# Loading a decoder layer's weights with two transfers under way from the first entry on, out of entries that lie side by side in HBM, with the norm of x by tokens and vs in column halves

## The chip, the cores and the metric

The program runs on 8 cores of one Trainium2 chip, each with its own copy of the inputs in HBM. A core has TensorE (PE) for matmuls, VectorE (DVE), ScalarE (ACT) and GpSimd (POOL) for the rest, SyncE (SP), which here only issues DMAs, and 16 DMA engines that move data between HBM and its SBUF. The metric is the device time of the slowest core in microseconds.

## What is computed

One layer of a decoder and a last norm, in float32, over 512 tokens of width 1024. Cut to what matters here:

```python
def rms_norm(x, g):
    y = x * lax.rsqrt(jnp.mean(x * x, axis=-1, keepdims=True) + EPS)
    return y * g
c_act = jax.nn.silu(c)
mod = c_act @ w_mod[l] + b_mod[l]                      # 6 vectors of 1024
h = rms_norm(x, g_mix) * (1 + scale_m) + shift_m
q, k, v, u, vs, gate_a, gate_s = split(h @ w_in)
y_attn = moba_attention(q, k, v) @ w_attn_br
y_sgu = spatial_gating(gelu(u), gelu(vs), g_sgu, w_sgu_s, b_sgu_s) @ w_sgu_br
merged = sigmoid(gate_a) * y_attn + sigmoid(gate_s) * y_sgu
x = x + gate_m * (merged @ w_out)
h = rms_norm(x, g_ffn) * (1 + scale_f) + shift_f
act, lin = split(causal_dwconv(h @ w_up, w_conv, b_conv))   # D_FF = 2816
x = x + gate_f * ((silu(act) * lin) @ w_down)
return rms_norm(x, g_final)
```

Inside `spatial_gating`, vs is normed over its 512 channels and then mixed over the tokens of a chunk of 128.

## The kernel before

Each core computes 64 of the 512 tokens to the end. Keys and values need all 512 tokens, vs a window of 192, everything else the core's 64 and two before them (ROWS = 66). x comes transposed, channels on partitions, its tokens turned so that the core's window stands first.

All weights pass once through a ring in SBUF (`ring`, SLOTS = 16 slots). `STREAM` lists in what order: 118 tiles of 128x1024 floats (`("tile", t)`) and 48 rows of w_mod (`("mod", m)`), two to an entry. An entry is 1 MB, 8 KB for each partition; there are 83. On SP `load(entry)` first waits until both things that lay in the slot 16 entries ago are used (`mod_used`, `tile_done`), then until entry - UNDER_WAY has landed (UNDER_WAY = 5, and 2 for the last END = 6 entries), and issues the transfer. The last two entries go in two halves each. Before the stream SP issues c, x in four pieces and `cols` (biases, gains, conv taps); before entry 18, three small loads (`w_near`, `w_far`, `few`). In HBM `stream` is laid out by partitions: partition, entry, 8 KB.

The rows of w_mod are not multiplied on PE. DVE multiplies each with silu(c) and sums (`sum_mods`, L466, one per row, in place in the ring). The mods 0 to 15 make shift and scale of the first norm; `early_mod(k)` takes the two for chunk k. The later ones lie between the tiles and are taken in their order, 12 of them right behind the first 16.

The norm of x, ahead of everything: ACT squares the even chunks of x (L345), DVE the odd ones (L488) and adds them up (L490, L493); PE multiplies with a matrix of ones, which sums over partitions and spreads the sum to all of them (L699); ACT takes the root (L352) and DVE the reciprocal (L498), all over 128x512. Then for each chunk k DVE multiplies with it (L501), ACT applies gain and shift (L357), and PE adds the chunk's part to k and v of all tokens (L710, L714).

Then come q (L672, the helper for all products that are by outputs, two halves of 64 columns at a time), vs by tokens (the window's first 128 tokens into bank 4, L733; the 64 others into 64 partitions of bank 5, L734), u, the two gates with attention and the mixing of vs between them, the branches, the output, the second norm, and the feed-forward part: per group of 256 channels four tiles up (L672), conv on ACT and DVE (L415, L624), and two groups later two tiles down (L855). The last four tiles down are taken in column parts (L888), and the last norm follows.

Between the tiles of u and of the gates stands the norm of vs: ACT gelu (L367, L368), DVE sums of squares (L530), mean (L532), root on ACT (L372), DVE reciprocal (L537) and product (L539).

## Time and profile before

| | us |
|---|---|
| median of 2 runs | 290.92 (290.73 to 291.11) |
| the profiled execution | 291.34 |
| its span on the slowest core (core 5) | 289.6 |
| spans of the eight cores | 284.8 to 289.6 |
| PE busy | 232.3 (80%) |
| PE weight loads busy | 156.0 (54%) |
| DVE busy | 127.2 (44%) |
| ACT busy | 61.4 (21%) |
| POOL busy | 13.0 (4%) |
| read from HBM on this core | 89.58 MB, 310 GB/s over the span |

The page is of one execution on the slowest of the cores. Busy time of PE is modelled for the ends of matmuls, so a busy PE is not PE at its peak. The chain of work is followed back from the last instruction, at each step to what released it. "issue" is time in which an engine waited for nothing that the profile shows. The execution is 1.7 us longer than the span.

### The profile page before, as it was taken

The page shows a single profiled execution, that of the slowest core. Times are in us where ns is not written, and L with a number is a line of the kernel's source. Part 1 is how long each engine was busy: PE and PEld are TensorE (multiplying, and loading weights), DVE is VectorE, ACT ScalarE, POOL GpSimd, SP SyncE. Part 2 cuts the span into 40 slices and gives each one's busy share as a digit, 9 for nine tenths or more (in the row PEclk, how much of TensorE's full clock was granted, in tenths as well). Part 3 has the DMA queues.
Part 4 walks back from the last instruction along what each step waited for, and adds up shares of the span by engine and source line. Part 5 has one row for each costly group of instructions (what it writes and reads, how often), then busy time and mean ns, then how long its engine had stood idle before and what let it go on. Part 6 is the DMA issues. An engine that isn't in the chain of part 4 may idle for free.

```text
span 289.6 us, 7191 instructions; the slowest of 8 cores (284.8 to 289.6 us)
## 1 busy us (share of the span) xinstructions
PE 232.3 (80%) x3194; PEld 156.0 (54%) x3194; DVE 127.2 (44%) x334; ACT 61.4 (21%) x144; POOL 13.0 (4%) x29
## 2 busy tenths in 40 slices
PE   5225999999999996998875885888697887787874
PEld 1002444444462266687775785876574566465643
DVE  0789344357993427546712113256532210222053
ACT  1532111111302025302420112132202220123042
POOL 0120000000000000000140000000060000000000
PEclk9999999999999997999979685888778888887787
DMA  6999999999999999999999999999999999948981
GB/s 132 315 333 343 329 342 326 334 333 278 359 319 333 351 321 333 332 330 329 336 335 327 330 313 337 342 322 332 330 337 333 328 341 334 334 175 295 279 303 38
DMA packets 13444, 90.30 MB, mean 312 GB/s; under 512 B 1507, under 2 KB 1891, under 8 KB 3046
## 3 DMA queue, kind: packets, MB, share of 16 engines
q1 hardware_dynamic: 13270, 89.75, 93.5%
q8 instruction: 25, 0.41, 0.5%
q10 hardware_dynamic: 144, 0.10, 0.1%
q14 instruction: 5, 0.04, 0.0%
HBM read 89.58 MB, written 0.26 MB: 310 GB/s over the span
## 4 chain that ended last, share of the span: by engine, by line
DMA 90%; DVE 4%; PE 3%; SPq 1%; issue 1%; ACT 0%; DVEq 0%
DMA ring<-stream 90%; DVE ring L466 3%; PE bank L888 1%; PE bank L855 1%; PE bank L672 1%; SPq L276 1%; SPq L287 0%; DVE h L501 0%; SPq L296 0%; ACT v L446 0%; PE bank L894 0%; PE bank L847 0%; ACT vs_squares L440 0%; SPq L284 0%; SPq L293 0%
## 5 line engine op out<-in xcount | busy, mean ns | idle before, releaser
L672 PE MATMUL bank<-h,ring 128*64 128x66 f32 x2176 | 83.6, 241 | 16.7 <-issue 8.7
L672 PEld LDWEIGHTS bank<-h,ring 128*64 128x64 f32 x2176 | 79.0, 153 | 26.2 <-issue 20.5
L466 DVE CUSTOM_DVE_ANT_0 ring<-ring,c_act 128x1024 f32<-128x1024 f32 x48 | 56.7, 1220 | 30.9 <-DMA ring<-stream 30.9
L624 DVE SCALAR_TENSOR_TENSOR conv<-bank,cols,conv 128x64 f32<-128x64 f32 x88 | 18.9, 278 | 70.6 <-ACT conv L415 70.2
L710 PE MATMUL bank<-h,ring 128*128 128x512 f32 x64 | 30.3, 617 | 6.3 <-ACT h L357 6.3
L855 PE MATMUL bank<-ring,glu 128*64 128x512 f32 x72 | 23.5, 782 | 11.5 <-DMA ring<-stream 11.5
L415 ACT ACTIVATE conv<-bank,cols 128x64 f32<-128x64 f32 x44 | 14.2, 403 | 79.2 <-PE bank L672 79.2
L714 PE MATMUL bank<-ring,h 128*128 128x512 f32 x64 | 28.8, 592 | 0.0
L710 PEld LDWEIGHTS bank<-h,ring 128*128 128x128 f32 x64 | 12.6, 200 | 23.5 <-issue 23.3
L714 PEld LDWEIGHTS bank<-ring,h 128*128 128x128 f32 x64 | 12.2, 190 | 15.3 <-issue 15.3
L855 PEld LDWEIGHTS bank<-ring,glu 128*64 128x64 f32 x72 | 6.3, 168 | 19.4 <-issue 19.4
L357 ACT ACTIVATE h<-h,mod,gain 128x512 f32<-128x512 f32 x8 | 6.5, 813 | 45.0 <-DVE h L501 45.0
L672 PE MATMUL bank<-merged,ring 128*64 128x66 f32 x256 | 11.0, 260 | 3.3 <-issue 2.8
L672 PEld LDWEIGHTS bank<-merged,ring 128*64 128x64 f32 x256 | 10.4, 173 | 3.8 <-issue 3.1
L338 POOL TENSOR_SCALAR kT<-ident,cols 128x128 f32<-128x128 f32 x8 | 4.7, 602 | 127.3 <-DVE gain L476 127.3
L549 DVE CUSTOM_DVE_ANT_0 probs<-bank,mask 66x512 f32<-66x512 f32 x8 | 5.2, 682 | 9.6 <-PE bank L690 9.6
L733 PE MATMUL bank<-ring,h 128*128 128x512 f32 x16 | 9.0, 645 | 0.0
L734 PE MATMUL bank<-ring,h 128*64 128x512 f32 x16 | 8.6, 618 | 0.0
L380 ACT COPY probsT<-bank 128x264 f32<-128x264 f32 x8 | 2.6, 382 | 23.7 <-PE bank L690 23.7
L672 PE MATMUL bank<-u,ring 128*64 128x66 f32 x128 | 6.2, 255 | 1.8 <-issue 1.8
L338 POOL TENSOR_SCALAR kT<-ident,mod 128x128 f32<-128x128 f32 x8 | 4.7, 603 | 64.1 <-DVE mod L472 64.1
L596 DVE SCALAR_TENSOR_TENSOR own<-bank,mod,own 128x66 f32<-128x66 f32 x8 | 2.3, 286 | 11.2 <-PE bank L672 11.2
(126 smaller groups left out, 186.7 us busy)
## 6 DMA issues: line engine op xcount, KB each, us to landing
ring<-stream SPq DMA_DIRECT2D x81, 1024.0 KB, 15.9
h<-xT SPq DMA_DIRECT2D x4, 512.0 KB, 8.4
ring<-stream SPq DMA_DIRECT2D x4, 512.0 KB, 5.5
out<-v SPq DMA_DIRECT2D x1, 160.0 KB, 1.9
spatial<-w_near SPq DMA_DIRECT2D x1, 148.5 KB, 15.3
spatial<-w_far SPq DMA_DIRECT2D x1, 148.5 KB, 17.9
cols<-columns SPq DMA_DIRECT2D x1, 136.0 KB, 10.1
out<-v ACTq DMA_DIRECT2D x1, 96.0 KB, 2.1
```

What stands on the lines that cost most here:

```text
L338: pool.tensor_scalar(diagonal[:, of * KC + c], ident[:], source[:, at + c:at + c + 1], None, ALU.mult) \
L357: act.activation(h[:, k], h[:, k], ACT.Identity, scale=gain[:, 0, k:k + 1], bias=mod[:, SHIFT_M + k:SHIFT_M + k + 1]).then_inc(h_ready, 1)
L415: act.activation(conv[:, g % 3, j], turned(UP_BANKS[g % 4])[:, j, HALO:], ACT.Identity, scale=cols[:, C_WCONV + 2 * 2 * FC + at:C_WCONV + ...
L466: dve.tensor_tensor_reduce(w, w, c_act[:], 1.0, 0.0, ALU.mult, ALU.add, mod_sum[:, MODS[i]:MODS[i] + 1]) \
L549: dve.tensor_tensor_reduce(probs[:, e], bank[e][:ROWS], mask[:], -1.0, -MASKED, ALU.add, ALU.min, small[:ROWS, 8 + e:9 + e]).then_inc(scor ...
L624: ins = dve.scalar_tensor_tensor(out=conv[:, g % 3, j], in0=turned(UP_BANKS[g % 4])[:, j, tap:tap + OWN], scalar=cols[:, at:at + 1], in1=c ...
L672: ins = pe.matmul(to[at], w[:, at], moving, start=first, stop=last)
L710: ins = pe.matmul(bank[c][:], w[:, c * P:(c + 1) * P], h[:, k], start=k == 0, stop=k == KC - 1)
L714: ins = pe.matmul(bank[4 + n][:], h[:, k, n * P:(n + 1) * P], w[:, N:], start=k == 0, stop=k == KC - 1)
L733: pe.matmul(bank[4][:], h[:, k, :P], w, start=k == 0, stop=k == KC - 1)
L734: ins = pe.matmul(bank[5][:LATER], h[:, k, P:WINDOW], w, start=k == 0, stop=k == KC - 1)
L855: ins = pe.matmul(bank[DOWN_BANK][OWN * e:OWN * (e + 1)], glu[:, f], tile_at(t)[:, e * N:(e + 1) * N], start=f == 0, stop=f == FC - 2 * LA ...
```

## The change

Four things are changed.

- SP keeps two entries under way from the first one on: entry e is issued when entry e - 2 has landed. The first entry goes in two halves with a semaphore each (`landed[0]`, `second_landed`).
- `stream` lies in HBM by entries: an entry is one piece of 1 MB, in it four blocks of 32 rows of 8 KB. Row n of block m goes to partition 4n + m.
- The norm of x is taken by tokens. PE sums the squares of each chunk into one column for each 128 tokens, the squares being what is loaded as weights and a column of ones what is streamed; root and reciprocal run over 128x4 numbers; ACT and DVE multiply the identity with them to four diagonals, and PE spreads these with a matrix of ones to 128x512, which ACT copies. silu(c) moves ahead, behind the first square.
- The 64 later tokens of vs stand in bank 5 as two column halves, one in each half of the partitions (128x256 and not 64x512). Gelu, squares, product and the spatial weights (`w_far`) follow; the two half sums are added by a matmul with `pair`.

```diff
-UNDER_WAY = 5
-
-END, UNDER_WAY_AT_END = 6, 2
+UNDER_WAY = 2
...
+QUAD = 4
...
+SUM_BANKS, RSTD_BANK = (0, 3, 4, 5), 7
...
+        diagonals = vs_squares[:, 0]
+
+        def rstd_by_tokens(n):
+
+            return diagonals[:, n * P:(n + 1) * P]
...
+            if PLACE[what] == 1:
+
+                engine.wait_ge(second_landed, 16)
...
-                done = entry - (UNDER_WAY if entry < len(STREAM) // PAIR - END else UNDER_WAY_AT_END)
-                if done >= 0:
-                    sp.wait_ge(landed[done % SLOTS], 16 * (done // SLOTS + 1))
+                if entry >= UNDER_WAY:
+                    sp.wait_ge(landed[(entry - UNDER_WAY) % SLOTS], 16 * ((entry - UNDER_WAY) // SLOTS + 1))
                 slot = entry % SLOTS
-                if entry < LAST_ENTRY:
-                    sp.dma_start(ring[:, slot], stream[:, entry]).then_inc(landed[slot], 16)
+                if not entry:
+                    for n, signal in enumerate((landed[slot], second_landed)):
+                        part = slice(n * TILE, (n + 1) * TILE)
+                        sp.dma_start(ring[:, slot, part], stream[entry, :, :, part].rearrange("m n f -> n m f")).then_inc(signal, 16)
+                elif entry < LAST_ENTRY:
+                    sp.dma_start(ring[:, slot], stream[entry].rearrange("m n f -> n m f")).then_inc(landed[slot], 16)
                 else:
                     for n in range(PAIR):
                         part = slice(n * TILE, (n + 1) * TILE)
-                        sp.dma_start(ring[:, slot, part], stream[:, entry, part]).then_inc(last_landed[PAIR * (entry - LAST_ENTRY) + n], 16)
+                        sp.dma_start(ring[:, slot, part], stream[entry, :, :, part].rearrange("m n f -> n m f")).then_inc(last_landed[PAIR * (entry - LAST_ENTRY) + n], 16)
...
-                    sp.dma_start(spatial[:LATER, 1], w_far).then_inc(sgu_landed, 16)
+                    sp.dma_start(spatial[:, 1, :GROUPS // 2 + 1], w_far).then_inc(sgu_landed, 16)
...
             for k in range(0, KC, 2):
                 act.wait_ge(x_landed[k // 2], 16)
                 act.activation(square(k), h[:, k], ACT.Square).then_inc(squared, 1)
-                if k >= WC:
-                    n = (k - WC) // 2
-                    act.wait_ge(c_spread, n + 1)
-                    act.activation(c_act[:, n * N:(n + 1) * N], bank[1 + n][:], ACT.Silu).then_inc(c_ready, 1)
-            act.wait_ge(squares_summed, 1)
-            act.wait_ge(consts_built, 1)
-            act.activation(rstd[:], bank[0][:], ACT.Sqrt, scale=1.0 / D_MODEL, bias=eps[:]).then_inc(root_ready, 1)
+                if not k:
+                    for n in range(2):
+                        act.wait_ge(c_spread, n + 1)
+                        act.activation(c_act[:, n * N:(n + 1) * N], bank[1 + n][:], ACT.Silu).then_inc(c_ready, 1)
+                if k == 2:
+                    load_root()
+            for n in range(TT):
+                act.wait_ge(squares_summed, n + 1)
+                act.activation(small[:, n:n + 1], bank[SUM_BANKS[n]][:, :1], ACT.Sqrt, scale=1.0 / D_MODEL, bias=eps[:]).then_inc(root_ready, 1)
+            act.wait_ge(rstd_found, 1)
+            for n in (0, 1):
+                act.activation(rstd_by_tokens(n), ident[:], ACT.Copy, scale=small[:, TT + n:TT + n + 1]).then_inc(rstd_diagonal[0], 1)
+            act.wait_ge(rstd_spread, 2)
+            act.copy(rstd[:], bank[RSTD_BANK][:]).then_inc(rstd_saved, 1)
...
-            act.activation(vs[:LATER, 1], bank[5][:LATER], ACT.Gelu_apprx_tanh).then_inc(vs_ready, 1)
+            act.activation(vs[:, 1, :WIDTH // 2], bank[5][:, :WIDTH // 2], ACT.Gelu_apprx_tanh).then_inc(vs_ready, 1)
             wait_tiles(act, T_GATES)
             act.activation(u[:], turned(6), ACT.Gelu_apprx_tanh).then_inc(u_ready, 1)
-            act.wait_ge(vs_mean_ready, 1)
+            act.wait_ge(vs_mean_ready, 2)
...
-                then(dve.tensor_tensor(square(k + 1), h[:, k + 1], h[:, k + 1], ALU.mult))
-                dve.wait_ge(squared, pair + 1)
-                ins = dve.tensor_tensor(square(k), square(k), square(k + 1), ALU.add)
-                if pair % 2:
-                    then(ins)
-                    dve.tensor_tensor(square(k - 2), square(k - 2), square(k), ALU.add).then_inc(summed_four, 1)
+                dve.tensor_tensor(square(k + 1), h[:, k + 1], h[:, k + 1], ALU.mult).then_inc(squared_too, 1)
+            dve.wait_ge(consts_built, 3)
+            dve.wait_ge(root_ready, TT)
+            dve.reciprocal(small[:, TT:2 * TT], small[:, :TT]).then_inc(rstd_found, 1)
+            dve.wait_ge(rstd_found, 1)
+            for n in (2, 3):
+                dve.tensor_scalar(rstd_by_tokens(n), ident[:], small[:, TT + n:TT + n + 1], None, ALU.mult).then_inc(rstd_diagonal[1], 1)
             dve.wait_ge(c_ready, 2)
             dve.wait_ge(cols_landed, 16)
             early_mod(0)
-            dve.wait_ge(root_ready, 1)
-            then(dve.reciprocal(rstd[:], rstd[:]))
             dve.wait_ge(own_saved, 1)
+            dve.wait_ge(rstd_saved, 1)
...
-                then(dve.memset(small[:, 0:2], 1.0))
-                for n, rows in enumerate((P, LATER)):
+                for n, width in enumerate((WIDTH, WIDTH // 2)):
                     dve.wait_ge(vs_ready, n + 1)
-                    then(dve.tensor_tensor_reduce(vs_squares[:rows, n], vs[:rows, n], vs[:rows, n], 1.0, 0.0,
-                                                  ALU.mult, ALU.add, small[:rows, n:n + 1]))
-                dve.tensor_scalar(small[:, 2:4], small[:, 0:2], 1.0 / WIDTH, EPS, ALU.mult, ALU.add) \
-                    .then_inc(vs_mean_ready, 1)
+                    part = vs[:, n, :width]
+                    dve.tensor_tensor_reduce(vs_squares[:, n, :width], part, part, 1.0, 0.0, ALU.mult, ALU.add, small[:, n:n + 1]) \
+                        .then_inc(vs_summed, 1)
+                dve.wait_ge(vs_summed, 2)
+
+                dve.wait_ge(vs_paired, 1)
+                for n, total in enumerate((small[:, :1], bank[5][:, :1])):
+                    dve.tensor_scalar(small[:, 2 + n:3 + n], total, 1.0 / WIDTH, EPS, ALU.mult, ALU.add).then_inc(vs_mean_ready, 1)
...
+            for k in range(KC):
+                pe.wait_ge(squared_too if k % 2 else squared, k // 2 + 1)
+                for n in range(TT):
+                    ins = halves(bank[SUM_BANKS[n]][:, :1], square(k)[:, n * P:(n + 1) * P], ones[:, :1], k == 0, k == KC - 1)
+                    if k == KC - 1:
+                        ins.then_inc(squares_summed, 1)
             for n in range(2):
-                pe.wait_ge(summed_four, n + 1)
-                ins = pe.matmul(bank[0][:], ones[:], square(4 * n), start=n == 0, stop=n == 1)
-            ins.then_inc(squares_summed, 1)
+                pe.wait_ge(rstd_diagonal[n], 2)
+                pe.matmul(bank[RSTD_BANK][:, n * N // 2:(n + 1) * N // 2], ones[:], diagonals[:, n * N // 2:(n + 1) * N // 2],
+                          start=True, stop=True).then_inc(rstd_spread, 1)
             pe.wait_ge(c_ready, 2)
-            pe.wait_ge(root_ready, 1)
...
-                    ins = pe.matmul(bank[5][:LATER], h[:, k, P:WINDOW], w, start=k == 0, stop=k == KC - 1)
+                    for e in range(2):
+                        ins = pe.matmul(bank[5][LATER * e:LATER * (e + 1), :N // 2], h[:, k, P:WINDOW], w[:, e * N // 2:(e + 1) * N // 2],
+                                        start=k == 0, stop=k == KC - 1)
                 ins.then_inc(tile_done, 1)
...
+                if i == 1:
+
+                    pe.wait_ge(vs_mean_ready, 2)
                 for j in range(WC):
                     t = T_GATES + i * WC + j
                     wait_landed(pe, ("tile", t))
                     dense(turned(4 + i % 2)[:, j], t, 0, BLOCKS, own_h).then_inc(tile_done, 1)
+                    if not i and j == 2:
+                        pe.wait_ge(pair_built, 2)
+                        pe.wait_ge(vs_summed, 2)
+                        pe.matmul(bank[5][:, :1], pair[:], small[:, 1:2], start=True, stop=True).then_inc(vs_paired, 1)
...
-                    .reshape(-1, PAIR, P, TILE).transpose(2, 0, 1, 3).reshape(P, -1, PAIR * TILE),
+                    .reshape(-1, PAIR, P // QUAD, QUAD, TILE).transpose(0, 3, 2, 1, 4).reshape(-1, QUAD, P // QUAD, PAIR * TILE),
```

Three places in the order of the engines. First SP at the start of the stream, where a row is one issue and `landedN` the semaphore of slot N. Before:

```order
L296 DMA cols<-columns 128x272
L287 DMA ring<-stream 128x2048 x5
L287 DMA ring<-stream 128x2048 [waits landed0]
L287 DMA ring<-stream 128x2048 [waits landed1]
L287 DMA ring<-stream 128x2048 [waits landed2]
```

And now:

```order
L317 DMA cols<-columns 128x272
L306 DMA ring<-stream 128x1x1024 x2
L308 DMA ring<-stream 128x1x2048
L308 DMA ring<-stream 128x1x2048 [waits landed0]
L308 DMA ring<-stream 128x1x2048 [waits landed1]
L308 DMA ring<-stream 128x1x2048 [waits landed2]
```

Five entries went out before the first wait; now two do, the first in halves, and the third entry waits for the first.

Second PE, from its first matmul to the second chunk of k and v. Before:

```order
L696 MATMUL bank<-c_act,ones 128x512 x2
L699 MATMUL bank<-kT,ones 128x512
L699 MATMUL bank<-v,ones 128x512
L710 MATMUL bank<-h,ring 128x512 x4
L714 MATMUL bank<-ring,h 128x512 x4
```

And now (`kT` and `v` hold the squares, `vs_squares` the diagonals):

```order
L729 MATMUL bank<-c_act,ones 128x512 x2
L705 MATMUL bank<-ones,kT 64x1 x32
L705 MATMUL bank<-ones,v 64x1 x32
L739 MATMUL bank<-vs_squares,ones 128x256 x2
L749 MATMUL bank<-h,ring 128x512 x4
L753 MATMUL bank<-ring,h 128x512 x4
```

Two wide matmuls became 64 of one column and two of 256.

Third DVE at the norm of vs, with what each row waits for. Before:

```order
L530 ISA vs_squares,small<-vs 128x512 [waits vs_ready,dve_order]
L530 ISA small 128x1
L530 ISA vs_squares,small<-vs 64x512 [waits vs_ready,dve_order]
L530 ISA small 64x1
L532 TENSOR_SCALAR small<-small 128x2 [waits dve_order]
L537 RECIPROCAL small<-small 128x2 [waits vs_root_ready]
```

And now:

```order
L560 ISA vs_squares,small<-vs 128x512 [waits vs_ready,mask_built]
L560 ISA small 128x1
L560 ISA vs_squares,small<-vs 128x256 [waits vs_ready]
L560 ISA small 128x1
L566 TENSOR_SCALAR small<-small 128x1 [waits vs_paired,vs_summed]
L566 TENSOR_SCALAR small<-bank 128x1
L570 RECIPROCAL small<-small 128x2 [waits vs_root_ready]
```

Between the sums and the mean DVE now waits for PE (`vs_paired`), whose matmul stands behind the third tile of the gates.

## Rows read from the trace of the kernel before

**Rows 1.** The page: chain that ended last, by engine and by line

```profile
DMA 90%; DVE 4%; PE 3%; SPq 1%; issue 1%; ACT 0%; DVEq 0%
```

**Rows 2.** The page: GB/s in 40 slices of 7.24 us

```profile
GB/s 132 315 333 343 329 342 326 334 333 278 359 319 333 351 321 333 332 330 329 336 335 327 330 313 337 342 322 332 330 337 333 328 341 334 334 175 295 279 303 38
```

**Rows 3.** The chain in order of time: start us, length us, what

```profile
4.90 15.58 DMA ring<-stream
...
51.53 15.95 DMA ring<-stream
...
70.94 0.01 DVE mod_sum L466
...
240.15 16.86 DMA ring<-stream
...
262.10 6.85 DMA ring<-stream
...
269.02 7.99 DMA ring<-stream
...
277.08 4.85 DMA ring<-stream
...
286.12 0.27 ACT small L443
```

**Rows 4.** The page: DMA issues, KB each, median us from issue to landing

```profile
ring<-stream SPq DMA_DIRECT2D x81, 1024.0 KB, 15.9
...
out<-v SPq DMA_DIRECT2D x1, 160.0 KB, 1.9
spatial<-w_near SPq DMA_DIRECT2D x1, 148.5 KB, 15.3
```

**Rows 5.** Windows of core 0 (2), 5 (3), 6 (1): engines' busy us, PEclk, DMA share, GB/s

```profile
200.00:250.00 50.00, 41.80 (x770) 32.85 (x768) 15.20 (x59) 8.39 (x27) 4.66 (x8) 0.79 0.99 330
262.00:278.00 16.00, 9.93 (x154) 6.25 (x151) 4.22 (x19) 5.08 (x13) 0.00 (x0) 0.79 0.92 277
...
20.00:25.00 5.00, 0.24 (x1) 0.28 (x2) 4.96 (x5) 0.81 (x1) 0.00 (x0) 1.00 1.00 352
...
200.00:250.00 50.00, 40.17 (x710) 29.74 (x706) 16.25 (x63) 8.88 (x29) 4.66 (x8) 0.79 0.99 334
262.00:278.00 16.00, 11.54 (x207) 8.36 (x207) 3.19 (x15) 3.57 (x11) 0.00 (x0) 0.75 0.95 307
...
20.00:25.00 5.00, 0.45 (x1) 0.48 (x2) 4.97 (x5) 0.81 (x1) 0.00 (x0) 1.00 0.97 306
```

**Rows 6.** Windows as above: core 4, then core 5

```profile
258.00:262.00 4.00, 3.17 (x79) 2.80 (x77) 0.00 (x0) 1.14 (x4) 0.00 (x0) 0.81 0.99 401
...
256.00:262.00 6.00, 4.85 (x76) 3.49 (x76) 1.92 (x9) 1.33 (x5) 0.00 (x0) 0.81 0.30 93
```

**Rows 7.** Instructions in order of time: start us, us, engine, line, what

```profile
12.97 0.69 DVE L488 TENSOR_TENSOR v<-h 128x512 f32<-128x512 f32 x1
...
16.39 2.07 PE L699 MATMUL bank<-v,ones 128*128 128x512 f32 x2 [3.19 <-DVE v L493]
...
19.58 3.35 DVE L498 RECIPROCAL rstd<-rstd 128x512 f32<-128x512 f32 x1
...
24.75 2.04 PE L710 MATMUL bank<-h,ring 128*128 128x512 f32 x2 [6.30 <-ACT h L357]
```

**Rows 8.** Lines: PE's products at 84 to 104 us, then L734's instructions

```profile
L672 PE MATMUL bank<-h,ring 128*64 128x66 f32 x92 | 2.9, 222 | 0.0
...
L734 PE MATMUL bank<-ring,h x16: 592/618/643, 87.7 to 102.5; 128*64 128x512 f32 x16
```

**Rows 9.** Waits (us, times, longest): SP's to 70 us; PE's at 206 to 256 us

```profile
SPq L284 <- DVE mod_sum L466: 9.6, 1, 9.6
...
PE bank L855 <- DMA ring<-stream: 6.4, 5, 2.3
PE bank L672 <- DMA ring<-stream: 4.0, 7, 1.4
```

More of the change, by code:

```diff
@@ L198, in decoder_slice @@
         squared = sem("squared")
-        summed_four = sem("summed_four")
+        squared_too = sem("squared_too")
         squares_summed = sem("squares_summed")
         root_ready = sem("root_ready")
+        rstd_found = sem("rstd_found")
+        rstd_diagonal = [sem(f"rstd_diagonal{n}") for n in range(2)]
+        rstd_spread = sem("rstd_spread")
+        rstd_saved = sem("rstd_saved")
         normed = sem("normed")
@@ L342, in _, with load_root @@
         def _(act):
+            def load_root():
+                act.activation(small[:1, 19:20], eps[:1], ACT.Sqrt)
+            act.wait_ge(consts_built, 1)
             for k in range(0, KC, 2):
@@ L390, in _ @@
             act.copy(attn[:], turned(7)).then_inc(attn_ready, 1)
-            def load_root():
-                act.activation(small[:1, 19:20], eps[:1], ACT.Sqrt)
             load_root()
@@ L516, in _ @@
             dve.wait_ge(sgu_landed, 16 * 2)
-            for n, rows in enumerate((slice(LATER, P), slice(0, LATER))):
-                weights, counts = spatial[rows, n, :GROUPS], spatial[rows, n, GROUPS:]
-                dve.tensor_tensor(weights, weights, counts.broadcast_to([LATER, GROUPS, ROWS]), ALU.mult).then_inc(spatial_masked, 1)
+            for n, (rows, groups) in enumerate(((slice(LATER, P), GROUPS), (slice(0, P), GROUPS // 2))):
+                weights, counts = spatial[rows, n, :groups], spatial[rows, n, groups:groups + 1]
+                dve.tensor_tensor(weights, weights, counts.broadcast_to([rows.stop - rows.start, groups, ROWS]), ALU.mult) \
+                    .then_inc(spatial_masked, 1)
             first = cols[:LATER, C_NEAR:].rearrange("p (g r) -> p g r", r=HALO)
@@ L537, in norm_vs @@
                 then(dve.reciprocal(small[:, 6:8], small[:, 4:6]))
-                for n, rows in enumerate((P, LATER)):
-                    dve.tensor_scalar(vs[:rows, n], vs[:rows, n], small[:rows, 6 + n:7 + n], None, ALU.mult) \
+                for n, width in enumerate((WIDTH, WIDTH // 2)):
+                    dve.tensor_scalar(vs[:, n, :width], vs[:, n, :width], small[:, 6 + n:7 + n], None, ALU.mult) \
                         .then_inc(vs_normed, 1)
```

17 lines of the change are left out of this document (13 added, 4 removed).

## The prediction, made before the changed kernel was run

> **What bounds the kernel now.** I read the chain that ended last first: 90% of the span is the weight stream, every engine together has under a tenth [rows 1]. The line of forty slices says the same: from the second slice on the DMA engines move data at 313 to 359 GB/s but for one slice of 278, until slice 36 falls to 175 and the next three stay at 279 to 303 [rows 2]. So I price the change by how far apart entries land. The stream has 83 entries of 1 MB (the page counts 81 whole issues [rows 4], the last two go in halves).
>
> The chain in order of time goes in steps of five entries: entry 1 has landed at 4.90 + 15.58 = 20.5, entry 74 at 240.15 + 16.86 = 257.0 [rows 3]. That is 73 entries and 0.3 MB of small loads [rows 4], which at 331 GB/s are 0.9 us: (257.0 - 20.5 - 0.9) / 73 = **3.23 us from landing to landing**. The first half of entry 82 has landed at 277.08 + 4.85 = 281.9 [rows 3]; the execution took 291.3, so 9.4 us lie behind. Everything then hangs on one number c, the distance between landings: T = 20.5 + 0.9 + 80.5 c + 9.4 = 30.8 + 80.5 c. With 3.23 it gives 290.8, against 291.3 for this execution and 290.9 for the median of the runs.
>
> 3.23 is the pace of the slowest of the 16 DMA engines, since an entry has landed when all have delivered. The rate of all together in the long stretches is 330 to 334 GB/s [rows 5], which is 1.049 MB / 0.331 = 3.17 us. The other 0.06 us is drift between the engines: five entries queued let the fast ones run ahead. Between 256 and 262 us that is paid: the queue is brought from five entries to two, this core's DMA share is 0.30 and its rate 93 GB/s [rows 6]. SP's wait of 11.5 us there stands under PE, but PE alone would hide that entry 77 also wants entry 75 landed; the chain calls that piece PE too [rows 3].
>
> **Two under way from the first entry on (UNDER_WAY).** SP issues entry e when e - 2 has landed. It takes 1.9 us from issue to landing for a small store [rows 4], so about that long nothing of e moves. What hides it is e - 1, 3.2 us of data. For an engine in step with the others the change costs nothing; an engine that finished e - 1 early stands idle until e comes, and then the slowest of each entry sets the pace, instead of the slowest over all. The trace has a stretch of it: the last six entries. At 262 to 278 us the cores move from 277 (core 0) to 307 GB/s (core 5) against 330 and 334 before, with DMA shares of 0.92 and 0.95 [rows 5]; and the chain needs 6.85 and 7.99 us for two entries, 3.4 and 4.0 apiece [rows 3]. 292 GB/s are 3.59 us: a cost of +0.42 per entry, the upper bound. That stretch begins with a drain and a restart and ends in halved entries, neither of which the middle of the stream has. Lower bound: nothing, c = 3.17, as the drift goes too.
>
> **Entries side by side.** Before, neighbouring partitions of an entry lie 83 x 8 KB = 664 KB apart; after, an entry is one piece of 1 MB, its rows in four blocks of 32, so that partitions 0, 4, 8, ... lie next to each other. Packets stay 8 KB, bytes the same. What can it give? Core 4 moved 401 GB/s at share 0.99 for 4 us in the old layout while core 5 stood at 93 [rows 6] (each time counted from the core's own start), so the engines can do more when other cores ask for less: the limit at 331 is the memory under all cores, and only there can the layout help. The best this core shows while all stream is 352 GB/s over 5 us, with core 6 at 306 in the same 5 us [rows 5]; c = 2.98. Bounds: nothing (3.17) to 401 GB/s (2.61), the latter only if cores stopped disturbing each other. I take 352, the nearest row with all cores at work, and know that it is one core's good moment: -0.19.
>
> The Trainium skill weighs in on both sides. "DMA: Bandwidth & Descriptors" (Latency and other measured facts) tells of row pitches at large powers of two that halve the rate and are cured by padding or contiguous tiles; 664 KB is no such pitch, so by that rule the layout would give nothing (the first rival). The "HBM Reference" (Specifications) gives a core about 358 GB/s when both cores of a pair stream: an estimate from it would be c = 2.93 and 267 us at best.
>
> Together: 3.17 - 0.19 + a part of the 0.42. The layout's gain and the cost of two are one thing seen twice: packets held up at random make the slowest of 16 late, and fewer of them mean less waiting. I take 0.12, somewhat over a quarter: c = 3.10, **T = 30.8 + 80.5 x 3.10 = 280.4 us**.
>
> **The norm by tokens.** It removes six DVE additions of 128x512, two 512-column matmuls, the root over 128x512 and the reciprocal of 3.35 us [rows 7]. It adds 64 one-column matmuls, four roots and a reciprocal over one column, four 128x128 diagonals, two 256-column matmuls and a copy. From the last x (13.0 [rows 7]): square 0.6, 16 matmuls 1.0 (2.9 us / 92 = 32 ns a record, two records each [rows 8]), four roots at 0.27 [rows 3], the reciprocal 0.3, two diagonals on each of ACT and DVE 0.6 (a fourth of L488's columns, at most half its time each), 512 columns of matmul 2.1, copy 0.7: 19.4 [rows 7]. The mods of chunk 0 are done at 19.6, where L498 began behind them; from L498's end to PE's first L710 it took 24.75 - 22.93 = 1.8 us; so 21.4 instead of 24.75 [rows 7]. 3.3 us earlier, and nothing in the sum: the stream does not wait. The bound if I am wrong about the one-column matmuls is nothing too, for PE has later slack.
>
> **vs in column halves.** L734's 16 records of 618 ns hold the same columns as before [rows 8]: from 0 to -4.3 us of PE, if the halves run side by side. DVE now sums, then waits for a one-column matmul that PE does only behind four u tiles and three gate tiles, about 7 us after the projection of vs has ended at 103 [rows 8], so at 110 or later, and no longer right behind its own sums. Queued behind that wait on DVE are the norm of vs, the first masks and two mods; PE's second pair of scores needs those masks, so PE stands some 3 us at the second group of gates. The cover: the list of PE's waits between 26 and 206 us has no landing in it, PE is behind the stream there; from 206 on it waits for landings twelve times, 10.4 us in 50 [rows 9]. At c = 3.10 entry 58 lands 7.4 us earlier than now. PE is busy 40.2 of 50 us there [rows 5], 2.6 of each 3.2 us entry, so it makes up 0.5 us an entry at c = 3.10, over 24 entries 12 us. Enough even if the new front gives PE nothing and it loses the 3 us.
>
> **The slots.** Entry 20 takes the slot of entry 4, whose mod 16 is summed at 70.9 [rows 3]; SP waited 9.6 us for it [rows 9], and the entries in flight hid that. Now entry 20 is asked for only when 18 has landed: 67.5 [rows 3] + 2 x 3.1 + the small loads, about 74.6. Cover 3.7 us, cost nothing; without it the stream would slip by the difference. The first entry in two pieces costs one more issue while x is still landing, nothing; the last two stay halved.
>
> **The rivals.** *The layout gives nothing, and two are nearly free*: c from 3.16 to 3.30, 285.2 to 296.4 us, within 2%. For it: every long stretch runs at 330 to 334 [rows 5], as a limit that no order of addresses moves would look. Against: the slices swing from 313 to 359 [rows 2], so something disturbs. Chance 0.2. *The gaps win* (the other side): at each entry's end the early engines stand idle for the 1.9 us to the next first byte; place: every issue; price: up to 0.42 x 80.5 = 34 us; with c = 3.59, 319.8 us, with half of it 302.9. It decides from c = 3.30 on, a cost of 0.32 when the layout gives 0.19, and of 0.13 when it gives nothing. For it: the only stretch with two under way, eight cores alike. Against: restart, drain and halves in that stretch, and the old layout. Chance 0.25. *PE or DVE becomes the bound*: needs c under about 2.8; chance under 0.02.
>
> **The numbers.** Forecast, faster by over 2%: c from 2.93 to 3.16, 266.7 to 285.2 us, chance 0.55, its own range. About 2% is what a measurement of this kernel can tell from no change. Range 268 to 304: it leaves out the worse half of the gaps (some 0.13) and the best end (0.04).
>
> **What would show it.** Right: the DMA lines at 340 to 350 GB/s in all slices up to the last, no slice like the 36th; issue to landing 6.2 us instead of 15.9; chain steps of two entries in 6.2; SP without a wait for mod_sum; PE's first projection near 21 us; PE waiting for landings from 190 us or before. Wrong: issue to landing of 6.6 us and more, a DMA share under 0.95 with 290 to 315 GB/s (gaps), or a share of 0.99 at 330 (layout without effect); or PE without waits for the stream to the end.

## The result, and the profile after

The changed kernel takes **328.96 us** (median of 11 runs, 325.33 to 331.09) against 290.89 us (10 runs, 290.28 to 291.28) before: 1.128 times as long, 95% interval 1.125 to 1.132. The two medians are of all runs; the ratio, here and below, compares only runs in the faster of the two states that a program on eight cores shows. I had forecast 280.4 and a range of 268 to 304. What happened is the rival "the gaps win", with a larger gap than I gave it.

The page of after, with the same views as [rows 1, 2, 4] (slices of 8.15 us; spans of the eight cores 317.7 to 326.0 us):

```profile
DMA  7989999999998899998999989998999698899982
GB/s 178 286 295 304 275 294 288 307 272 315 290 301 286 276 262 292 320 239 281 278 294 299 293 265 279 294 280 309 288 288 294 233 277 277 243 296 287 316 256 82
...
DMA 92%; PE 3%; DVE 2%; SPq 1%; issue 1%; ACT 0%; DVEq 0%
...
ring<-stream SPq DMA_DIRECT2D x80, 1024.0 KB, 7.3
```

The stream is the bound as before, but from the second slice to the third from the end it runs at 233 to 320 GB/s, against 313 to 359 with one slice of 278 in the like stretch of [rows 2]. Issue to landing is 7.3 us instead of 15.9 [rows 4]. The forecast wanted 6.2, and had named 6.6 and more with 290 to 315 GB/s as the sign of gaps.

The chain in order of time, core 0, now in steps of two entries (five in [rows 3]):

```profile
92.33 6.34 DMA ring<-stream
98.75 7.25 DMA ring<-stream
106.07 6.97 DMA ring<-stream
113.12 8.05 DMA ring<-stream
121.24 8.63 DMA ring<-stream
```

A step is 6.3 to 8.6 us where 6.2 was forecast. Windows of core 0, columns as in [rows 5]:

```profile
96.00:98.00 2.00, 2.00 (x11) 0.62 (x10) 0.00 (x0) 0.00 (x0) 0.00 (x0) 1.00 0.95 369
98.00:100.00 2.00, 2.00 (x11) 0.70 (x8) 1.23 (x2) 0.00 (x0) 0.00 (x0) 1.00 0.60 229
100.00:102.00 2.00, 2.00 (x8) 0.58 (x7) 0.00 (x0) 0.00 (x0) 0.00 (x0) 1.00 1.04 414
102.00:104.00 2.00, 1.14 (x6) 0.20 (x4) 0.00 (x0) 0.81 (x2) 0.00 (x0) 1.00 0.98 348
104.00:106.00 2.00, 0.00 (x0) 0.00 (x0) 0.00 (x0) 0.06 (x1) 0.00 (x0) 0.87 0.85 164
...
100.00:200.00 100.00, 73.50 (x1526) 62.43 (x1525) 37.39 (x107) 20.82 (x54) 4.68 (x8) 0.88 0.95 283
```

Within 10 us the rate goes 369, 229, 414, 348, 164 GB/s. The engines can move 414; in the two poor windows their busy share is 0.60 and 0.85, so part of them idle and the others are slow: 164 GB/s at a share of 0.85 is not a queue that has run empty. Over 100 us the DMA share is 0.95 at 283 GB/s, where [rows 5] has 0.99 at 330.

The front and vs went nearly as priced. PE's sums in columns, its spread of the diagonals, its first projection (us, as [rows 7]), and DVE behind the matmul with `pair`:

```profile
12.30 3.58 PE L705 MATMUL bank<-ones,v 128*64 128x1 f32 x64 [0.16 <-ACT v L371]
17.25 2.07 PE L739 MATMUL bank<-vs_squares,ones 128*128 128x256 f32 x4 [1.38 <-ACT vs_squares L383]
21.70 6.30 PE L749 MATMUL bank<-h,ring 128*128 128x512 f32 x8 [2.37 <-ACT h L390]
...
118.28 0.15 DVE L566 TENSOR_SCALAR small<-small 128x1 f32<-128x1 f32 x1 [8.14 <-PE bank L845]
```

A one-column record took 56 ns (3.58 us for 64) where 32 were priced, and the first projection still came within 0.3 us of the forecast. The 64 later tokens of vs, core 0, by lines from 84 to 112 us, before and after:

```profile
L734 PE MATMUL bank<-ring,h 128*64 128x512 f32 x16 | 8.6, 618 | 0.0
...
L774 PE MATMUL bank<-ring,h 128*64 128x256 f32 x32 | 5.2, 404 | 0.0
```

The column halves save 3.4 us of PE, within the 0 to 4.3 of the forecast.

Waits of core 0 (us, times, longest), SP's and then PE's over the whole span:

```profile
SPq L301 <- DMA ring<-stream: 207.1, 67, 5.0
SPq L308 <- DMA ring<-stream: 49.3, 14, 9.5
...
SPq L308 <- DVE mod_sum L495: 0.8, 2, 0.4
```

```profile
PE bank L705 <- DMA ring<-stream: 31.7, 22, 3.2
...
PE bank L909 <- DMA ring<-stream: 23.1, 8, 6.2
```

While it streams, SP on this core waits for little but landings (also 1.0 us for PE), and the 9.6 us for `mod_sum` [rows 9] are 0.8. PE waits 55 us for entries.

**Where in an entry's time the loss lies.** From the same trace I counted the 8 KB packets of entries 25 to 70 by the time since SP's latest issue, over all eight cores: the rate at which they start, and how long one takes.

| us since the latest issue | 0.5-1 | 1-1.5 | 1.5-2 | 2-2.5 | 2.5-3 | 3-3.5 | 3.5-4 |
|---|---|---|---|---|---|---|---|
| before, GB/s | 329 | 327 | 330 | 328 | 332 | 328 | 325 |
| after, GB/s | 318 | 324 | 280 | 243 | 240 | 257 | 312 |
| after, one packet, us | 0.37 | 0.39 | 0.47 | 0.50 | 0.50 | 0.42 | 0.37 |

Before, the issue leaves no mark, and a packet takes 0.39 us throughout. After, there is a hole from 1.5 to 3.5 us behind each issue, and at either side of it the rate is near the old one. Entry e is issued when e - 2 has landed; then e - 1 alone is left. Part of the hole is engines without a packet: e - 1 has run out on them and e has not begun. The other part is packets that take longer (0.50 us against 0.37 to 0.39).

The same records give the shares. Of the 3.22 us of an entry before, an engine is without any packet for 0.03 and busy with its eight packets of the stream for 3.16; of the 3.66 after, 0.27 and 3.35. So of the 0.45 us that an entry takes longer, 0.24 are idle engines and 0.20 longer packets. Only the first half is what the prediction calls a gap. Whether a long packet is one that waits for its first byte, the records do not tell.

### The profile page after: what moved, and what is told of

It reads as the page before. It is cut to its first block, busy times and chain, and to the rows that moved or that the text cites. A ratio compares the mean times of both kernels' runs of the same rounds, so it can differ in the third digit from the quotient of the medians.

```text
span 326.0 us, 7486 instructions; the slowest of 8 cores (317.7 to 326.0 us)
## 1 busy us (share of the span) xinstructions
PE 237.7 (73%) x3340; PEld 161.4 (50%) x3340; DVE 119.8 (37%) x330; ACT 62.9 (19%) x151; POOL 12.7 (4%) x29
## 4 chain that ended last, share of the span: by engine, by line
DMA 92%; PE 3%; DVE 2%; SPq 1%; issue 1%; ACT 0%; DVEq 0%
DMA ring<-stream 92%; PE bank L705 1%; PE bank L909 1%; DVE ring L495 1%; SPq L294 1%; PE bank L942 0%; SPq L301 0%; PE bank L896 0%; PE bank L897 0%; DVE h L530 0%; SPq L312 0%; SPq L317 0%; ACT v L475 0%; ACT vs_squares L469 0%; PE bank L948 0%
## 5 line engine op out<-in xcount | busy, mean ns | idle before, releaser
L705 PEld LDWEIGHTS bank<-h,ring 128*64 128x64 f32 x2176 | 77.8, 152 | 36.6 <-issue 18.4
L749 PE MATMUL bank<-h,ring 128*128 128x512 f32 x64 | 31.7, 643 | 5.3 <-ACT h L390 5.3
L749 PEld LDWEIGHTS bank<-h,ring 128*128 128x128 f32 x64 | 12.8, 205 | 23.3 <-issue 17.9
L909 PEld LDWEIGHTS bank<-ring,glu 128*64 128x64 f32 x72 | 6.3, 167 | 34.2 <-issue 30.8
L705 PE MATMUL bank<-merged,ring 128*64 128x66 f32 x256 | 8.9, 223 | 6.4 <-DMA ring<-stream 5.2
L705 PEld LDWEIGHTS bank<-merged,ring 128*64 128x64 f32 x256 | 8.1, 137 | 7.2 <-DMA ring<-stream 3.6
L783 PE MATMUL bank<-kT,qT 64*66 64x512 f32 x16 | 5.8, 731 | 5.9 <-DVE mask L543 5.0
L705 PE MATMUL bank<-u,ring 128*64 128x66 f32 x128 | 5.5, 247 | 2.5 <-DMA ring<-stream 2.5
```

The source lines that it names most:

```text
L705: ins = pe.matmul(to[at], w[:, at], moving, start=first, stop=last)
L749: ins = pe.matmul(bank[c][:], w[:, c * P:(c + 1) * P], h[:, k], start=k == 0, stop=k == KC - 1)
L783: pe.matmul(bank[e][:ROWS], qT[rows, p], kT[rows, p], start=True, stop=True).then_inc(scores_done, 1)
L909: ins = pe.matmul(bank[DOWN_BANK][OWN * e:OWN * (e + 1)], glu[:, f], tile_at(t)[:, e * N:(e + 1) * N], start=f == 0, stop=f == FC - 2 * LA ...
```

## The experiments

Each is against the kernel before, on the same chip in the same call. "Landings" is the mean distance of two landings over entries 25 to 70, from the 16 landing events of each entry and over the eight cores; it is c of the prediction's sum. e1 to e4 ran on one chip, e5 to e8 on a second, e9 to e12 on a third, e13 to e16 on a fourth, e17 and e18 on a fifth; the ratio is always to the kernel before on the same chip.

| run | depth | source | norms | us | ratio (95%) | landings, us | issue to landing |
|---|---|---|---|---|---|---|---|
| before | 5, end 2 | old | old | 290.9 | 1 | 3.217 | 16.0 |
| after | 2 | blocks | new | 329.0 | 1.128 (1.125-1.132) | 3.663 | 7.2 |
| e1 | 2 | old | old | 315.2 | 1.091 (1.083-1.099) | 3.522 | 7.0 |
| e2 | 5, end 2 | blocks | old | 286.9 | 0.995 (0.992-0.999) | 3.140 | 15.4 |
| e3 | 2 | blocks | old | 320.7 | 1.108 (1.098-1.119) | 3.601 | 7.1 |
| e4 | 5, end 2 | old | new | 288.1 | 0.998 (0.994-1.003) | 3.175 | |
| e5 | 3, end 2 | old | old | 287.0 | 0.999 (0.996-1.001) | 3.174 | 9.4 |
| e7 | 2 | plain | old | 316.3 | 1.100 (1.095-1.105) | 3.546 | 7.0 |
| e8 | 5, end 2 | plain | old | 288.0 | 1.002 (0.999-1.005) | 3.168 | |
| e9 | 3 | blocks | new | 285.8 | 0.991 (0.988-0.995) | 3.148 | 9.4 |
| e10 | 5, end 2 | blocks | new | 287.3 | 0.998 (0.995-1.001) | 3.155 | |
| e11 | 2 | old, long issue | old | 318.6 | 1.105 (1.098-1.112) | 3.590 | |
| e12 | 5, end 2 | blocks | old | 287.3 | 0.999 (0.996-1.003) | 3.152 | |
| e15 | 3, end 2 | blocks | old | 293.3 | 1.005 (1.002-1.008) | 3.191 | |
| e17 | 2 | old | new | 315.1 | 1.089 (1.083-1.096) | 3.483 | |
| e18 | 2 | blocks | new | 319.5 | 1.109 (1.104-1.114) | 3.568 | |

### The parts alone (e1 to e4)

e1, before with two under way:

```diff
-UNDER_WAY = 5
+UNDER_WAY = 2
```

> The kernel before with UNDER_WAY = 2 for the whole stream and nothing else. Theory of the gaps (the wait for entry e - 2 leaves early DMA engines idle, whatever the layout): the time rises by most of the 38 us of the changed kernel, 315 to 330 us, issue to landing about 7.3 us, GB/s about 280 to 290. Theory of the layout (entries side by side make the cores disturb each other, two under way is nearly free): 286 to 296 us.

e2, before with the blocks of after as its source:

```diff
-                    sp.dma_start(ring[:, slot], stream[:, entry]).then_inc(landed[slot], 16)
+                    sp.dma_start(ring[:, slot], stream[entry].rearrange("m n f -> n m f")).then_inc(landed[slot], 16)
...
-                    .reshape(-1, PAIR, P, TILE).transpose(2, 0, 1, 3).reshape(P, -1, PAIR * TILE),
+                    .reshape(-1, PAIR, P // QUAD, QUAD, TILE).transpose(0, 3, 2, 1, 4).reshape(-1, QUAD, P // QUAD, PAIR * TILE),
```

> The kernel before with the entries side by side in HBM in four blocks of 32 rows, five (at the end two) under way as before. Theory of the gaps: the same as before or, as I forecast of the layout, faster, 275 to 291 us. Theory of the layout: slower, 305 to 329 us, with long packets also where five are queued.

e3 is both edits. e4 is after with the source and the depths of before, so the norm of x, vs in halves and the halved first entry are what is left ("norms" in the table).

> The kernel before with both, two under way and entries side by side, and with neither of the two norm changes. If the stream alone is the cause, this stands at the time of the changed kernel, 325 to 333 us. If the two causes multiply, it lies above the sum of the two single steps; if the norms matter it stays well below 325 us.

> The changed kernel with the old layout and five (at the end two) under way: only the norm of x by tokens and vs in column halves are left of the change. I forecast nothing in the time for both, since the stream is the bound: 289 to 292 us, PE's first projection near 21 us instead of 24.75. Rival: the new waits of DVE and PE at the norm of vs reach the stream through the ring: 293 us or more.

One line, the depth, brings 9.1 points; with the blocks it is 10.8 on the same chip (e3). e1's page, DMA line and issues:

```profile
GB/s 190 312 311 297 318 333 294 331 288 306 301 285 331 298 285 304 264 280 308 297 281 249 284 286 309 281 303 312 292 282 324 303 329 276 277 283 299 289 273 50
...
ring<-stream SPq DMA_DIRECT2D x81, 1024.0 KB, 7.1
```

The table of packets has the same hole in e1: 338, 331, 278, 233, 243, 292, 335 GB/s from 0.5 to 4 us behind the issue. The norms change nothing (0.998), and the blocks with five under way bring 0 to 0.5% (e2 and its repetition e12) where I had counted on 5%. With two under way the blocks seem to cost 1.7 points more (e3), but the intervals of e1 and e3 touch; e18 against e17, below, shows it.

### How deep is enough (e5, e9, e10)

e5 is before with `UNDER_WAY = 3`; e9 is after with `UNDER_WAY = 3`; e10 is after with five, and two at the end.

> The kernel before with UNDER_WAY = 3 (at the end 2) and nothing else. In the run with two, the first engine of an entry delivered 2.0 us after the last engine of the entry before, so every entry had a hole at its start; with five under way it delivers before. Theory of the late start (what lies ahead at the issue must cover the latency of about 2 us and the spread of the engines): with three, two entries (6.3 us) lie ahead and the hole is gone, 288 to 293 us. Theory of the lockstep (every issue waits for the slowest of 16 engines of one entry, so the pace is the mean of the slowest): the loss falls slowly with the depth, 298 to 306 us.

> The changed kernel with one number altered: UNDER_WAY = 3 for the whole stream. Theory of the late start: the whole loss is gone, ratio to the kernel before 0.985 to 1.000 (the four blocks give landings 3.14 us apart, and the last entries are not brought down to two). Rival, that side by side costs by itself once engines are kept in step: 1.01 or more, with packets of over 2 us left in the trace.

> The changed kernel with five under way (two for the last six entries), everything else of the change kept. Late start: ratio 0.985 to 0.998, as three. If the four blocks quicken the stream and the norms take PE's and DVE's lag out of the ring, this is under the run with the blocks alone (0.995), since SP's waits for mod_sum and PE shrink; if the norms do nothing here either, it equals it.

A third entry takes the whole loss away: 0.999 in the old kernel, 0.991 in the new one. e5's windows of core 0, same stretch as above:

```profile
96.00:98.00 2.00, 2.00 (x5) 0.49 (x4) 1.94 (x5) 0.00 (x0) 0.00 (x0) 1.00 0.99 360
98.00:100.00 2.00, 2.00 (x5) 0.49 (x4) 0.28 (x3) 0.00 (x0) 0.00 (x0) 1.00 1.02 348
100.00:102.00 2.00, 2.00 (x5) 0.49 (x4) 0.00 (x0) 0.00 (x0) 0.00 (x0) 1.00 1.01 344
102.00:104.00 2.00, 2.00 (x5) 0.49 (x4) 0.00 (x0) 0.00 (x0) 0.00 (x0) 1.00 0.94 320
104.00:106.00 2.00, 2.00 (x30) 0.95 (x31) 0.88 (x3) 1.07 (x2) 0.00 (x0) 1.00 1.00 356
```

No window falls under 320. Windows of 100 us, core 0 of e1 and then of e5:

```profile
100.00:200.00 100.00, 88.19 (x1585) 66.92 (x1585) 37.29 (x105) 20.78 (x54) 4.66 (x8) 0.80 0.96 302
...
100.00:200.00 100.00, 78.95 (x1702) 69.00 (x1703) 39.57 (x113) 23.66 (x60) 4.67 (x8) 0.88 0.99 332
```

By packets e5 stands at 327 to 347 GB/s at every time behind the issue, 0.38 to 0.39 us each: no hole. From e5 to e1 an engine's idle time in an entry goes from 0.03 to 0.19 us and its eight packets from 3.11 to 3.30: the one number, the depth, moves both parts of the loss, about half each. The step is sharp: between two and three under way lie 9 points, between three and five none.

**e9 has the lowest ratio of this case**, 0.991 (0.988 to 0.995): all of the loss is gone, and it stands 0.9% under the kernel before, less than the 2% that I called no change. What gives the 0.9% is not shown. e9 needs no drain from five to two, which [rows 6] shows as 93 GB/s over 6 us, and it has the norms; e15, with the drain at the end and without the norms, stands at 1.005, but on another chip. e9's slowest core tells of another bound. Cores and core 2's windows and waits:

```profile
core 1: 280.6 us, clock 0.957
core 2: 285.1 us, clock 0.875
```

```profile
100.00:150.00 50.00, 48.99 (x694) 34.03 (x694) 18.27 (x51) 10.80 (x26) 0.00 (x0) 0.75 1.00 336
```

```profile
SPq L325 <- DVE v L697: 17.0, 1, 17.0
SPq L301 <- PE bank L705: 11.5, 4, 3.3
```

On this core PE is busy 49 of 50 us at a mean granted clock of 0.75, SP waits 11.5 us for PE to free slots, and the output is ready 17 us after SP's last issue. The chain that ends last on it has no landing of the stream in it, so PE sets the end there, at 285; the other seven cores end at 280.1 to 281.9. The clock alone is not the reason for the 285: cores 3, 4 and 5 have the same 49 busy us at 0.77 in this stretch and lower means over the span (0.855 to 0.858), and they end 3 to 4 us earlier. Why core 2 is later stays open.

### Half the bytes (e16)

What do the engines need by themselves? e9, and from entry 16 to 80 only the first half of each entry is loaded.

```diff
-                    sp.dma_start(ring[:, slot], stream[entry].rearrange("m n f -> n m f")).then_inc(landed[slot], 16)
+                    part = slice(0, PAIR * TILE if entry < SLOTS else TILE)
+                    sp.dma_start(ring[:, slot, part], stream[entry, :, :, part].rearrange("m n f -> n m f")).then_inc(landed[slot], 16)
```

> The changed kernel with three under way, where the entries from 16 to 80 load only their first half, so the second tile of each is computed on stale numbers; all instructions of the engines stay. It shows where PE and DVE alone would end. My forecast held PE no bound before landings 2.8 us apart, 256 us. If the engines are the bound just under the stream, as the trace of the changed kernel with three suggests (its stream ends 17 us before the output is written on the slowest core), this is 277 to 285 us.

It takes 255.7 us, 0.878 (0.873 to 0.883) of before, well under the 277 to 285 that I expected; it leaves out half of each later entry, so its results are wrong. Two cores of the profiled execution, which took 259.2 us:

```profile
core 1: 237.5 us, clock 0.993
core 2: 257.3 us, clock 0.955
```

PE waits for no landing of the stream on either core. In another execution, of 256.8 us, the cores end between 241.7 us (granted clock 0.976) and 254.9 us (0.941). So at clocks of 0.90 to 0.99 the engines need some 238 to 257 us, and a faster stream would bring no more than that. In e9 they end later: core 2 was granted 0.75 from 100 to 150 us, where e16's core 2 had 0.97.

### Smaller transfers (e6, e14, e13)

e6 is before with each entry as two transfers of 512 KB with a semaphore each, four of them under way; e14 the same with ten.

```diff
+                for n in range(PAIR):
+                    done, of_pair = divmod(PAIR * entry + n - 4, PAIR)
+                    if done >= 0:
+                        sp.wait_ge(landed[PAIR * (done % SLOTS) + of_pair], 16 * (done // SLOTS + 1))
+                    part = slice(n * TILE, (n + 1) * TILE)
...
+                    sp.dma_start(ring[:, slot, part], stream[:, entry, part]).then_inc(signal, 16)
```

> The kernel before with every entry in two transfers of 512 KB, each with its own semaphore, and four halves under way: 2 MB in flight at an issue as with two whole entries, but 1.5 MB and not 1 MB ahead of the new transfer when it is issued. Theory of the late start: 4.7 us lie ahead instead of 3.2 us, most of the 27 us loss goes, 290 to 300 us. Theory that 2 MB in flight are too few as such: 312 to 318 us, as with two whole entries.

> The kernel before with every entry in two halves by columns and ten halves (5 MB) under way. If the rows of 4 KB set the pace of the four halves (315 GB/s), this is no faster than they were, 293 to 298 us. If their loss was what is left of the late start, it is gone here: 287 to 290 us.

e6 takes 296.9 us, 1.031 (1.027 to 1.035); e14 295.7, 1.017 (1.013 to 1.020). Both have 2 MB or more in flight and 4 KB packets; e14, with 5 MB, still costs 1.7 points, which I put down to the packets. What is left for the depth in e6 is some 1.4 points, from two chips. e1 has the same 2 MB in flight and loses 9.1: at its issues 1 MB lies ahead, at e6's 1.5 MB. That speaks for the amount that lies ahead at the moment of the issue and against the bytes under way; but e6 also waits for half an entry at a time, and no run separates this from the amount.

e13 was to separate the two by halves of 64 partitions with 8 KB packets (`ring[rows, slot]`, `rows` the lower or upper 64).

> The kernel before with every entry in two transfers of 64 partitions each, rows of 8 KB kept, and four of them under way: again 2 MB in flight and 1.5 MB ahead at the issue. Theory of the late start: the hole is closed as in the four halves by columns (DMA share 0.99 there), and the 9 us that those still lost were their rows of 4 KB: 286 to 291 us. Rival, that 2 MB in flight cost something as such: 295 us or more, as by columns.

It took 402.4 us (390.6 to 404.7; before 291.0) and can't tell what it was made for. Its page:

```profile
GB/s 204 242 235 232 236 238 252 254 223 227 222 225 224 224 223 229 230 228 231 228 227 226 228 223 227 227 228 235 226 219 226 226 228 227 230 225 229 228 271 64
```

About 226 GB/s, steady, and its packets took 0.57 us on average against 0.39 before. The DMA share is 1.02 from 100 to 200 us on core 1, so no engine idles and the loss is not a late start. The expectation of 286 to 291 us was far off; why transfers of 64 partitions are slower no run shows.

### The layout and the length of the issue (e7, e8, e11, e12, e15, e17, e18)

In e7 and e8 an entry is one piece of 1 MB in the plain order of partitions, `stream[entry]`, with two and with five under way.

> The kernel before with two under way and each entry one piece of 1 MB in plain order of partitions (no blocks of 32 rows, so the issue names two dimensions and takes SP 0.33 us and not 0.54 us). If the layout costs more than it gives with two under way because the issue takes 0.2 us longer, this is at or under the run with two alone: 305 to 315 us. If adjacent addresses themselves cost with two under way (packets of over 2 us appear there), it stands at the run with both: 318 to 324 us.

> The kernel before with the plain contiguous entries and five under way. If side by side is what quickened the stream (landings 3.14 us apart and not 3.22), this is as fast as the run in four blocks, ratio 0.990 to 0.999; if the four blocks that put partitions 0, 4, 8 next to each other were what did it, it stands at the kernel before, ratio 0.998 to 1.003.

SP's issue takes 0.33 us with the old and the plain source and 0.54 us with the blocks, whose source has three dimensions. e11 is e1 with the old addresses named in three dimensions, so with the long issue:

```diff
-                    sp.dma_start(ring[:, slot], stream[:, entry]).then_inc(landed[slot], 16)
+                    sp.dma_start(ring[:, slot], stream[:, :, entry].rearrange("m n f -> n m f")).then_inc(landed[slot], 16)
```

> The kernel before with two under way and its old layout (entries 664 KB apart by partitions), but the rows named in three dimensions, so that an issue takes SP 0.54 us and not 0.33 us as in the changed kernel. If the later start costs one for one, the landings move 0.1 us further apart (half of 0.21 us, since an issue answers for every second landing in a chain of two) and the time rises by about 8 us over two under way alone, to 319 to 325 us. If the extra of the run with both (1.108 against 1.091) comes from the addresses, this stays at 312 to 317 us.

e12 repeats e2. e15 is e2 with three under way. e17 is e4 with two under way, e18 the changed kernel again, on one chip with e17.

> The kernel before with the four blocks and five under way once more, beside the changed kernel with five on the same chip: ratio 0.991 to 0.999 as before. Its difference to the changed kernel with five is what the two norm changes give once the stream is a little faster: 0 to -3 us if the ring's waits for DVE and PE matter, 0 if not.

> The kernel before with the four blocks and three (at the end two) under way, without the norm changes. Against the changed kernel with three (0.991): if the norms bring that gain by taking PE's lag out, this is at 0.996 to 1.002; if blocks in step with three bring it, 0.989 to 0.994.

> The changed kernel with the old layout: two under way and the two norm changes, issues of 0.33 us. The run with two and the four blocks stood at 1.108, the changed kernel at 1.128; the norms should explain the difference if it is one. If they do, this stands about 0.02 above two under way alone (1.091), at 1.11; if they add nothing, at 1.085 to 1.10, and the difference lay between the chips.

> The changed kernel once more, on the chip of the run before it. If the difference to the run with two and four blocks (1.108) lay between the chips, 1.10 to 1.12; otherwise 1.125 to 1.132 again. Against the run with two and the norms it shows what the blocks and their longer issue cost: 0.01 to 0.02.

Three readings. With five under way the layout moves the time by 0.5% at most: plain 1.002, blocks 0.995 and 0.999. With two under way it counts: e18 against e17 on one chip gives 2.0 points for the blocks with their longer issue. The long issue alone stands 1.4 points over e1 (e11), but on another chip and with intervals that overlap, so its time is not shown. Its trace does show where it acts: from 1.5 to 3.5 us behind the issue e11 moves 302, 240, 208 and 247 GB/s, where e1 has 278, 233, 243 and 292, so the hole comes later. What of the 2.0 points is the issue and what the addresses stays open. Third, the changed kernel costs 10.9% on this chip and 12.8% where it was first timed. Whether that is the chip or the time of the call is not shown, but differences of a point or two between runs of different chips are to be read with it in mind, also e15's 1.005 against e5's 0.999 and e9's 0.991. e15 fell in neither of its expected ranges.

With five under way SP waits for slots more often in some runs. e2's slowest core, core 4:

```profile
SPq L285 <- DVE mod_sum L467: 26.6, 5, 9.3
SPq L285 <- PE bank L673: 12.0, 5, 5.1
```

On the slowest core before it was one wait of 9.6 us for `mod_sum` and one of 11.5 for PE. It is no price of the blocks alone: e4, with the old source, has four waits of 18.8 us in all for `mod_sum` on core 2, and e2's core 7 has one of 9.0. The DMA engines did not feel it: from entry 25 to 70 e2's are without a packet for 0.01 us of each entry.

## Why the prediction was wrong

**The bound and the sum: right.** The stream sets the end in both kernels, and T = 30.8 + 80.5 c holds: with the measured landings it gives 314.3 for e1 (315.2 measured), 286.3 for e5 (287.0), 284.2 for e9 (285.8) and 325.7 for after (327.8 in the profiled execution). It is 2.5 to 3.3 us short for e10 and e2, so it can't rank kernels 1% apart, and e9's agreement proves little, as PE sets the end on its slowest core.

**The term for two under way: wrong, and the larger of two misses.** I had 0.42 as an upper bound, from the last six entries of [rows 3, 5], and took 0.12, "somewhat over a quarter", arguing that restart, drain and halves made that stretch worse than the middle would be. e1 measured 3.522, 0.35 over the 3.17 of the drained stream: four fifths of the bound. In after it is 0.49, over the bound, with the blocks in it. In the sum, 0.35 in place of 0.12 gives 298.9 us; the layout's term at nothing, with 0.12 kept, gives 295.6. Either one alone turns the forecast from faster to slower; both together give 314.2, e1's time. The stretch was a good picture of the new state, and what I held against it weighed little.

**What I had wrong in the mechanism.** I had "what hides it is e - 1, 3.2 us of data", and called the cost nothing for an engine in step. The engines' landings of one entry lie 1.4 to 1.5 us apart even with two under way. So the earliest have under 2 us of data left when the issue comes, and SP's issue and the way to the first byte stand against that (1.9 us for a small store, issue to landing, [rows 4]). The hole from 1.5 to 3.5 us behind the issue is where this puts it, and e5 shows that a third entry closes it. The rival had engines that stand idle, and that is about half of the cost (0.17 of e1's 0.35 us); the other half is packets that take longer (0.18), which neither the forecast nor the rival had. How the idle half divides between the way to the first byte and the spread of the engines no run measures apart, nor why the packets in the hole take 0.50 us.

**The layout's term, -0.19: wrong, its rival right.** Measured with five under way it is -0.05 to -0.08 (e2, e8, e12 against 3.217), and about nothing against 3.17; in time 0 to 0.5%. The 352 GB/s of [rows 5] was one core's good moment, as I wrote, and I used it nonetheless. The Trainium skill, "DMA: Bandwidth & Descriptors" (Latency and other measured facts), ties slow pitches to large powers of two; the runs agree that 664 KB costs nothing (e8, 1.002). The Trainium skill, "HBM Reference" (Specifications), would have about 358 GB/s for a core when both of a pair stream; the best windows of 50 us here reach 345 (e2 and e12, 100 to 150 us).

**The coupling of the two: wrong.** "Packets held up at random make the slowest of 16 late, and fewer of them mean less waiting": with two under way the blocks made it worse (e18 against e17), perhaps by the longer issue, which my list of costs didn't have.

**Norm and vs at nothing: right.** e4 0.998; e10 0.998 against e12's 0.999 on one chip. The first projection was to start at 21.4 and started at 21.7 (24.75 in [rows 7]). DVE's mean was to come at 110 or later and came at 118.3 after 8.1 us of waiting; the stream covered it.

**The slots: right on the slowest core, not on all.** On core 0 of after no wait for `mod_sum` is over 0.4 us; core 1 waited 4.2 us once, and ended 1.8 us before core 0.

**PE as the bound "under 2.8": too far off.** On e9's core 2 PE sets the end at c = 3.15; e16 shows that where more clock is granted it could go lower. My sum of PE's slack came from cores 0 and 5 at 0.79 between 200 and 250 us, one stretch, and not from the core and the stretch with the least.

**The chances.** The rival nearest to what happened had 0.25, and its own price, 319.8 at c = 3.59, lies 9 us under the result. The range ended at 304, in the middle of that rival.

## What to carry to other kernels

A transfer's start must be hidden by what is still queued on the earliest DMA engine, at the moment of its issue: here 1 MB ahead cost 9%, 2 MB nothing, and more than that brought nothing. Try the depth alone and one step deeper before other edits are weighed; 3 instead of 2 turns this change from 1.128 (1.109 on a second chip) into 0.991 (on a third). Read the busy share of the DMA engines together with their rate: here a share of 0.95 went with a loss of 14% in rate, as the packets had grown longer too. Where the old trace has a stretch that already runs in the new state, price by that stretch, and leave it only for a measured reason.

## What the runs showed of the hardware that I had not expected

- With two transfers of 1 MB under way packets get longer as well as fewer: 0.50 us in the hole against 0.37 to 0.39 at either side. Longer packets are about half of the loss (e1 against e5: 0.18 of 0.35 us an entry).
- A source of three dimensions makes SP's issue 0.54 us instead of 0.33 at the same bytes and rows.
- Transfers of 64 partitions with 8 KB rows ran at 226 GB/s in total, four under way; column halves of all 128 partitions with 4 KB rows at 314 (four) and 320 (ten), whole entries at 330 to 336.
- The same two kernels differ by 12.8% in one call and by 10.9% in another, on another chip.
